# Attention scores as 64-row and 32-row products, and the second projection's first tiles prepared in the mLSTM

**Profile.** The page is one execution under the profiler, slowest core; times in us unless marked ns, Lnnn a source line. Parts: engine busy times, 40 slices in busy tenths (PEclk is TensorE's granted clock), DMA queues, the critical chain, the costliest instruction groups (busy, mean ns, idle before and its releaser), DMA issues. The chain is left out here.

```text
span 3549.6 us, 49528 instructions
## 1 busy us (share of the span) xinstructions
PE 3367.1 (95%) x18689; PEld 2323.6 (65%) x18689; DVE 1839.7 (52%) x2970; ACT 1114.0 (31%) x3015; POOL 696.9 (20%) x567
## 2 busy tenths in 40 slices
PE   6999999999989999989998899999999989799998
PEld 3555555555556777765554688887788879666665
DVE  3122222222235555545554785866858648577674
ACT  1121211212125555431110352543623355122221
POOL 0000000000020000000000554544444411333341
PEclk9999999999979999998999899999999998899999
DMA  8521212212164100005331454544445468765662
GB/s 286 186 73 57 80 58 77 76 56 74 46 170 107 50 22 22 18 13 193 110 116 49 125 152 124 147 128 125 130 130 165 123 188 215 210 181 156 172 180 62
DMA packets 422191, 412.61 MB, mean 116 GB/s; under 512 B 133300, under 2 KB 356960, under 8 KB 419808
## 3 DMA queue, kind: packets, MB, share of 16 engines
q1 hardware_dynamic: 374888, 366.78, 35.5%
q10 hardware_dynamic: 40232, 19.55, 2.2%
q0 software_dynamic: 6864, 23.47, 2.2%
HBM read 281.72 MB, written 128.01 MB: 115 GB/s over the span
## 5 line engine op out<-in xcount | busy, mean ns | idle before, releaser
L575 PE MATMUL a_bank<-k_big,a_hT 128*128 128x512 f32 x1024 | 444.9, 592 | 0.0
L2348 DVE SCALAR_TENSOR_TENSOR d_cv<-d_xb,k_wconv,d_cv 128x512 f32<-128x512 f32 (+1 forms) x288 | 386.3, 1354 | 11.6 <-ACT d_cv L2199 3.6
L575 PEld LDWEIGHTS a_bank<-k_big,a_hT 128*128 128x128 f32 x1024 | 192.1, 190 | 229.7 <-issue 229.6
L1099 PE MATMUL c_ps<-k_big,c_q 96*128 96x512 f32 (+3 forms) x576 | 236.5, 541 | 0.0
L3082 PE MATMUL r_bank<-k_w_next,r_mixT 128*128 128x512 f32 x512 | 231.9, 601 | 0.0
L1550 PE MATMUL m_bank<-m_w_out,m_mixT 128*128 128x512 f32 x512 | 223.8, 595 | 0.0
L1226 ACT ACTIVATE c_prob<-c_ps,c_negmax 128x1024 f32<-128x1024 f32 (+7 forms) x200 | 170.5, 856 | 51.4 <-DVE c_negmax L1305 33.2
L1308 DVE TENSOR_REDUCE c_part<-c_ps 128x1 f32<-128x1024 f32 (+8 forms) x136 | 129.0, 972 | 102.1 <-PE c_ps L1099 83.3
L1550 PEld LDWEIGHTS m_bank<-m_w_out,m_mixT 128*128 128x128 f32 x512 | 96.6, 191 | 115.8 <-issue 115.8
L1198 ACT ACTIVATE c_probT<-c_pst 128x512 f32<-128x512 f32 (+3 forms) x166 | 93.2, 562 | 243.5 <-PE c_pst L1112 242.9
L1112 PE MATMUL c_pst<-k_consts,c_prob 128*128 128x128 f32 x1124 | 164.1, 281 | 1.7 <-ACT c_probT L1198 1.0
(11 more groups left out here) (431 smaller groups left out, 6283.4 us busy)
## 6 DMA issues: line engine op xcount, KB each, us to landing
k_big<-in_c_w_in SPq DMA_DIRECT2D x64, 1024.0 KB, 6.0
k_n_kv<-scratch_qkv SPq DMA_DIRECT2D x17, 1024.0 KB, 5.4
scratch_qkv<-d_ts SPq DMA_DIRECT2D x64, 256.0 KB, 2.3
a_w_ada<-in_c_w_ada SPq DMA_DIRECT2D x16, 768.0 KB
l_kT<-scratch_g_kT SPq DMA_DIRECT2D x17, 512.0 KB, 5.3
l_qT<-scratch_g_qT SPq DMA_DIRECT2D x17, 512.0 KB, 6.1
k_n_kT<-scratch_g_kT SPq DMA_DIRECT2D x17, 512.0 KB, 6.0
r_qT<-scratch_g_qT SPq DMA_DIRECT2D x17, 512.0 KB, 7.7
```

The lines of the kernel that those rows point to most:

```text
L575: mm = nc.tensor.matmul(o[:n, 0:w], hT[u][:, k, :n], weights[:, k, at:at + w], start=(k == 0), stop=(k == KD - 1))
L1099: mm = nc.tensor.matmul(ps[:, o:o + e - a], q[k % 2][0:DQ, h, :], keys_of(DQ, h, a, e), start=True, stop=True)
L2348: ins = nc.vector.scalar_tensor_tensor(cv[e][:, 0:w], m[:, j:j + w], K["wconv"][:, j * NB + b:j * NB + b + 1], cv[e][:, 0:w], ALU.mult, AL ...
```

**Starting point.**

- median of three runs: 3552.37 us (3551.09 to 3552.77)
- profiled execution: 3551.16 us, span 3549.6 us
- TensorE matmul busy: 3367.1 us, 95%
- TensorE weight load busy: 2323.6 us, 65%
- VectorE busy: 1839.7 us, 52%
- ScalarE busy: 1114.0 us, 31%
- attention: about 1030 to 1570 us of the span
- mLSTM: about 1570 to 1937 us

**Reference program.**

```python
def block_attend(q, k, v, qpos, kpos):            # 8 heads, q and k of 64 + 32 (rotary) values, v of 64
    s = jnp.einsum('bqhd,bkhd->bhqk', q, k).astype(jnp.float32) * (q.shape[-1] ** -0.5)
    mask = (kpos // CHUNK)[None, :] <= (qpos // CHUNK)[:, None]        # CHUNK = 64
    p = jax.nn.softmax(jnp.where(mask, s, -jnp.inf), axis=-1).astype(v.dtype)
    return jnp.einsum('bhqk,bkhd->bqhd', p, v)
...
    k = jnp.concatenate([kv[..., :QK_NOPE],
                         jnp.broadcast_to(kr_all[:, :, None, :], (bsz, s_len, MLA_HEADS, QK_ROPE))], axis=-1)
...
        for layer in range(DEPTH):
            if layer % 2 == 0:
                shift, scale, gate = adaln(c, a_w_ada, a_b_ada)
                hn = rmsnorm(x, a_g_norm) * (1 + scale) + shift
                y, kv_new, kr_new, C1, n1, m1 = mla_mlstm_mixer(...)
            else:
                shift, scale, gate = adaln(c, c_w_ada, c_b_ada)
                hn = rmsnorm(x, c_g_norm) * (1 + scale) + shift
                y, conv1, S1 = gdn_mixer(...)     # begins with hn @ w_in
            x = x + gate * y
```

**Modification.** Scores: the 64 rows without position lie on the lower or the upper half of the partitions, by the parity of the key block; the query's 64 rows are there on both halves. The 32 rotary rows lie on one of four quarters, and the query's rotary rows on all four. Each unit's key blocks are dealt out to 2 banks (T up to 8) or to 4 banks (T over 8) in turn. One bank gets one 64-row product, the bank of the diagonal block a one-row product of 64 columns that adds the mask, and one 32-row product that accumulates the rotary part. The maximum and the exponential work on whole columns of banks at once, in one piece where T is a multiple of the number of banks, else in two. All of a unit's pieces are announced with its last product, and its first product waits for all banks that it writes. The loads of queries and keys are split accordingly, and go out from SyncE's queue.

Second projection: the modulation rows, the normalised and turned first four tiles (taken from the mLSTM's output while it is in SBUF) and their block differences are made in the mLSTM, at its tiles 1 to 7; they leave the prelude.

```diff
+        lanes = {t: 2 if tiles[t] <= 8 else 4 for t in order}
+        full = {t: tiles[t] // lanes[t] for t in order}
+        pieces = {t: 2 if t == TS or full[t] and tiles[t] % lanes[t] else 1 for t in order}
...
+                mine = (0, 1, 2, 3) if lanes[t] == 4 else ((0, 1), (0, 2), (1, 2))[s % 3] if 14 <= s < 4 * H else ((0, 1), (2, 3))[s % 2]
+                spots[s] = mine
+                split = [mine] if full[t] else []
+                split += [mine[0:tiles[t] % lanes[t]]] if tiles[t] % lanes[t] else []
+            before[s] = max(last_in.get(b, 0) for b in mine[0:tiles[t]])
...
+        def load_qR(eng, t, c):
+
+            for b in range(4):
+                eng.dma_start(qR[32 * b:32 * b + DR, 4 * c:4 * c + 4, :], sc["qT"][DN:DQ, 4 * c:4 * c + 4, t * P:(t + 1) * P]).then_inc(qR_in[c], 16)
...
+                if before[s]:
+                    pe.wait_ge(expd, before[s])
...
-                        e = b - P if b == keys[t] else b
-                        if e > a:
-                            mm = nc.tensor.matmul(ps[:, o:o + e - a], q[k % 2][0:DQ, h, :], keys_of(DQ, h, a, e), start=True, stop=True)
-                        if b > e:
-                            mm = nc.tensor.matmul(ps[:, o + e - a:o + b - a], q[k % 2][:, h, :], keys_of(MASKED, h, e, b), start=True, stop=True)
-                    mm.then_inc(scored, 1)
+                m = lanes[t]
+                some = [b for b in range(m) if b < tiles[t]]
+                count = {b: (tiles[t] - b + m - 1) // m for b in some}
+                for b in some:
+                    half = slice(64 * (b % 2), 64 * (b % 2) + DN)
+                    where = kN[half, h, b // 2:b // 2 + (m // 2) * (count[b] - 1) + 1:m // 2, :]
+                    nc.tensor.matmul(ps4[:, spots[s][b], 0:count[b] * P], q[k % 2][half, h, :], where, start=True, stop=False)
+                b = t % m
+                r, edge = 32 * QUAD[b], count[b] * P
+                nc.tensor.matmul(ps4[:, spots[s][b], edge - 64:edge], hide[r:r + 1, 0:P], hide[r:r + 1, P:], start=False, stop=False)
...
+                for b in sorted(some, key=lambda b: QUAD[b] % 2):
+                    rows_ = slice(32 * QUAD[b], 32 * QUAD[b] + DR)
+                    mm = nc.tensor.matmul(ps4[:, spots[s][b], 0:count[b] * P], qR[rows_, h, :], kR[rows_, 0:count[b], :],
+                                          start=False, stop=True)
+                mm.then_inc(scored, pieces[t])
...
# SyncE's queue, attention
+            sp.wait_ge(o_full, 5)
             load_group(2)
             load_group(3)
+            for p in range(5, NT):
+                next_qR(p, 0)
+                next_qR(p, 1)
+                next_q(p + 2)
...
# mLSTM, TensorE
+                if t == 1:
+                    turn_modulation()
+                if 0 <= t - 3 < FIRST_X:
+                    turn_x(t - 3)
...
# mLSTM, VectorE
+            def scale_x(k):
+                dve.wait_ge(c_squared, k + 1)
+                nc.vector.tensor_scalar(cxs[:, 1:2], cxs[:, 0:1], EPS, None, ALU.add).then_inc(c_mean, 1)
+                if k >= 1:
+                    done(dve, "hx1", k - 1)
+                dve.wait_ge(c_rstd, k + 1)
+                nc.vector.tensor_scalar(cxn[:, :], xo[k % 2][:, :], cxs[:, 2:3], None, ALU.mult).then_inc(c_scaled, 1)
...
# second projection, TensorE
-            pe.wait_ge(past_in, 48)
-            nc.tensor.transpose(tok[0][:, 1, 0:32], mrow[:, :], ident[0:32, 0:32])
+            pe.wait_ge(past_in, 16)
             nc.tensor.transpose(tok[0][:, 0, 0:3 * NB], prow[:, :], ident[0:3 * NB, 0:3 * NB]).then_inc(pastT, 1)
-            for k in range(4):
-                for h in range(2):
-                    x_half(k, h)
...
# second projection, VectorE
-            for k in range(4):
-                scale_x(k)
-                if k >= 1:
-                    turned_x(dve, False, k - 1, 1)
-            dve.wait_ge(mod_set, 2)
-            turned_x(dve, False, 3, 1)
-            differences(0)
```

More of the change, by code:

```diff
@@ L365, in load_pair, with first_blocks, block_place, block_differences @@
     eng.dma_start(pair_slot(K, i % C_RING), io["c_w_in"][:, c0:c0 + 2 * P].rearrange("(k p) n -> p k n", p=P)).then_inc(loaded, 16)
+C_HALF, C_HS = 2 * P, DEC // 2
+B11, B21, B22, T1, T2, T3, T4, B12 = range(8)
+def first_blocks(K):
+    at = C_RING * KD * 2 * P
+    return K["big"][:, at:at + 8 * 4 * (C_HALF + C_HS)].rearrange("p (s k n) -> p s k n", s=8, k=4)
+def block_place(h, t):
+    j = t % 4
+    return ((B11, B12) if h == 0 else (B21, B22))[j // 2], slice(j % 2 * P, (j % 2 + 1) * P)
+def block_differences(eng, part, ready, before):
+    for c, (out, one, two) in enumerate(((T1, B12, B11), (T2, B22, T1), (T3, B22, B12), (T4, B21, T2))):
+        if out in (T2, T4):
+            eng.wait_ge(ready, before + c - (out == T4))
+        eng.tensor_tensor(part(out), part(one), part(two), ALU.subtract).then_inc(ready, 1)
 def load_qkv(sp, sc, K, t, got):
@@ L859, in sem @@
             return nc.alloc_semaphore("c_" + name)
-        MASKED = DQ + 1
-        groups_kT = [key_group(K, g) for g in range(4)]
+        past_kT = [past_group(K, g) for g in range(2)]
+        kN = plain_keys(K)
+        kR = sb("kR", [P, 4, P])
+        qR = sb("qR", [P, H, P])
+        hide = sb("hide", [P, P + 64])
         new_kT = sb("new_kT", [DQ, H, DEC])
         v = sb("v", [P, NT + 1, H * DV])
-        q = [sb(f"q{u}", [MASKED, H, P]) for u in range(2)]
+        q = [sb(f"q{u}", [P, H, P]) for u in range(2)]
         prob = [sb(f"prob{u}", [P, SEQ]) for u in range(3)]
@@ L879, in attend @@
         s_keys_in = [sem(f"s_keys_in{h}") for h in range(2)]
-        first_keys_in, q_set, mask_set = (sem(n) for n in ("first_keys_in", "q_set", "mask_set"))
+        hide_set = sem("hide_set")
+        rope_in = [sem(f"rope_in{g}") for g in range(2)]
+        qR_in = [sem(f"qR_in{c}") for c in range(2)]
         s_vals_in = sem("s_vals_in")
@@ L929, in attend @@
         last_unit = {t: max(s for s in range(N) if units[s][0] == t) for t in order}
-        piece_no, group_no, parts_no, banks, before_bank = {}, {}, {}, {}, {}
-        last_in, n_part, nxt = [0] * 4, 0, 0
+        piece_no, group_no, parts_no, banks, before, spots = {}, {}, {}, {}, {}, {}
+        last_in, n_part, nxt = {}, 0, 0
         for s in range(N):
             t = units[s][0]
[L936 to L943, removed]
+            if t == TS:
+                mine = [(nxt + c) % 4 for c in range(3)]
+                nxt = (nxt + 3) % 4
+                split = [mine[:2], mine[2:]] if mine[0] < 3 else [mine[:1], mine[1:]]
+            else:
+                mine = (0, 1, 2, 3) if lanes[t] == 4 else ((0, 1), (0, 2), (1, 2))[s % 3] if 14 <= s < 4 * H else ((0, 1), (2, 3))[s % 2]
[3 more added lines that the diff above has]
+            before[s] = max(last_in.get(b, 0) for b in mine[0:tiles[t]])
             for i, some in enumerate(split):
@@ L955, in span, with piece, turned_at @@
         def span(s, i):
+            c0 = 512 * sum(len(banks[s, x]) for x in range(i))
+            return c0, min(c0 + 512 * len(banks[s, i]), keys[TS]), 512 * banks[s, i][0]
+        def piece(s, i):
             t = units[s][0]
-            c0 = 512 * sum(len(banks[s, x]) for x in range(i))
-            return c0, min(c0 + 512 * len(banks[s, i]), keys[t]), 512 * banks[s, i][0]
+            if t == TS:
+                c0, c1, o = span(s, i)
+                return ps[:, o:o + c1 - c0], prob[s % 3][:, c0:c1]
+            m, F, some = lanes[t], full[t], banks[s, i]
+            bank_ = ps4[:, some[0]:some[-1] + 1:max(some[-1] - some[0], 1) if len(some) == 2 else 1, :]
+            if F and i == 0:
+                return bank_[:, :, 0:F * P], prob[s % 3][:, 0:m * F * P].rearrange("p (b n) -> p b n", b=m)
+            r = len(some)
+            return bank_[:, :, F * P:(F + 1) * P], prob[s % 3][:, m * F * P:(m * F + r) * P].rearrange("p (b n) -> p b n", n=P)
+        def turned_at(s, j):
+            t = units[s][0]
+            if t == TS:
+                return j * P
+            m, F = lanes[t], full[t]
+            return (j % m * F + j // m) * P if j // m < F else j * P
         def all_exp(s):
@@ L993, in load_q @@
             t = order[k]
-            eng.dma_start(q[k % 2][0:DQ, :, :rows(t)], sc["qT"][:, :, t * P:t * P + rows(t)]).then_inc(q_in[k % 2], 16)
+            if t == TS:
+                for c in range(2):
+                    hs = slice(4 * c, 4 * c + 4)
+                    eng.dma_start(q[k % 2][0:DQ, hs, :DEC], sc["qT"][:, hs, SEQ:SEQ + DEC]).then_inc(q_in[k % 2], 16)
+                return
+            for half in range(2):
+                eng.dma_start(q[k % 2][64 * half:64 * half + DN, :, :], sc["qT"][0:DN, :, t * P:(t + 1) * P]).then_inc(q_in[k % 2], 16)
+        def load_qR(eng, t, c):
+            for b in range(4):
+                eng.dma_start(qR[32 * b:32 * b + DR, 4 * c:4 * c + 4, :], sc["qT"][DN:DQ, 4 * c:4 * c + 4, t * P:(t + 1) * P]).then_inc(qR_in[c], 16)
         @block.sync
```

(116 more changed lines are left out.)

151 lines of the change are left out of this document (95 added, 56 removed).

**Estimate beforehand.** Attention was taken as bound by TensorE. 3552 - 27 (saved slots) + 80 (wait) + 14 (score work) + 10 (loads) - 20 (prelude) + 7 (mLSTM) = 3616 us, taken as 3600, range 3550 to 3645.

**Effect.** New time over old: 1.0515, so slower.

The changed kernel takes 3735.04 us (median of three runs, 3733.93 to 3737.44) against 3552.37 us: ratio 1.0515, 95% interval 1.0501 to 1.0529. It is 183 us slower. The profiled execution has a span of 3732.1 us.

A forecast was written before the change was run, and what follows sets the result against it.

The forecast's parts named there:

- a wait of 1.4 us a unit will appear: Attention from T = 9: next unit's score waits for all exponentials; 1.4 us in 48 two-piece units, 80 us in all.
- Running halves and quarters side by side saves 34 us from T = 9, less 7 for the mask.: Attention scores from T = 9: four quarters together save 20 slots for 8 heads, 34 us, 7 going to mask products.
- Up to eight key blocks it costs 14 us, and late loads some 10.: Attention scores up to T = 8: odd-T slots 7 us, mask products 7; query loads behind key loads some 10.
- The prelude gives 20 us, the mLSTM takes 7.: Second projection's prelude credited 20 us, its DMA wait partly staying; mLSTM charged 7 us for 32 transposes and their waits.
- The way it could have been faster: Attention: chain hides behind TensorE's queue, only saved slots and prelude count, about 3520 us; faster by over 0.2%: chance 0.20.
- another 16 us, for waits that would overlap: The sum of 3616 us was taken as 3600, since part of the waits will overlap with copies and uncounted work.

The follow-up runs named there:

- run 96: Not a follow-up run: the words say that TensorE had run (executed) 96-row products at clock 0.50 in the kernel before the change; no time of its own.

**Why the forecast had the side right and the size wrong.**

The kernel became 183 us slower; the forecast's sum was 64 us slower, its final figure (3600 us) 48. T below is the number of 128-row key blocks that a query tile sees (T = t + 1 in tile t), and a score block the time from a unit's first score product to the next transpose.

The main cause that the runs isolate is a wait, and it makes about a third of the loss. With more than eight key blocks, a unit now fills all four PSUM banks (the buffers that TensorE writes its scores to), announces them only with its last product, and the next unit may not write before the whole maximum and exponential are done. TensorE stands still 61 us of the 460 us of query tiles 8 to 15, where it stood 3 of 381 before; 51.5 us of that are waits for the exponential. Shortening only the maximum in these tiles took 54 us off the changed kernel, and putting only this announcement and release into the old kernel, with its old products, added 90 us (3551 to 3641 us). Of the 183 us, 79 lie in these tiles.

The forecast had this wait. The step that failed is the rest: it priced everything up to eight key blocks at 24 us (14 for the score work, 10 for late loads) and had no term for the clock, and there 97 us were lost, in longer score blocks (by an estimate some 48 us in the 56 units that can be compared) and with TensorE at half clock for 85 us longer. The second failed term is the 27 us that the split products were to save; they cost 4.

Point by point:

- **"TensorE bounds attention, and a wait of 1.4 us a unit will appear."** Right in its mechanism, and somewhat too large. The forecast summed the chain (maximum, combining, exponential) against the transposes and values that hide it, and charged 80 us. The waits for the exponential are 51.5 us. Counted wider, from the start of the product before to the start of the next score, the gap grew from 0.11-0.20 us to medians of 0.7 to 1.35 us, about 62 us over 64 units. With the 4 us of longer score blocks that leaves some 13 of the 79 us; among them are a wait of 3.3 us for a load of rotary keys and 4.8 us in which transposes waited for copies. The gap is least where the unit has one piece (0.72 at T = 12, 0.86 at T = 16) and most with two (1.35 at T = 15), as forecast.
- **"Running halves and quarters side by side saves 34 us from T = 9, less 7 for the mask."** This term was wrong: it measured +4 us, not -27. Summed over T = 9 to 16 a score block takes 22.1 us after and 21.6 before, times 8 heads. The products do run side by side. In the trace of T = 16 the eight instructions of the 64-row products start in four pairs, and without the mask the eight of 32 rows take 1.14 us, where one by one they would take 3.4 us (8 times the 0.43 us between two such starts before). But the plan for it, four steps for the pairs and two for the quarters at 0.43 us each, is 2.56 us, and the score block took 3.19: 0.2 us is the mask product (shown by leaving it out), and 0.43 us lies beside the three changes from 128 to 64 to 32 to 128 rows, where four of the steps between starts take 0.53 us instead of 0.43. The forecast put those changes at nothing, and the mask at 0.1 us. The Trainium skill, TensorEngine Tiling (Array Packing), Key Properties, says that a change of tiling mode drains the TensorE; the 0.1 to 0.2 us at each change agrees with that, though no run took the changes away alone. The Trainium skill, TensorE: Matmul & The Clock Gate, Measured speedup vs the span model, gives 3.07 times for four products of 32 rows and 512 columns; here it was 3.0 times (3.4 over 1.14 us, an estimate, as no run took them one by one).
- **"Up to eight key blocks it costs 14 us, and late loads some 10."** This was the largest miss: tiles 0 to 7 with the sample grew by 97 us, 66 up to the sample and 31 in tiles 4 to 7. In tiles 4 to 7 the score block is 0.5 to 0.8 us longer (1.14 to 1.90 us at T = 5), 20 us in 32 units; the forecast counted slots and a mask of 0.1 us, where the mask alone is 0.2 and the changes of rows come on top. In tiles 0 to 2 the score block grew at the same half clock: from 0.4-0.6 to 1.87 us at T = 1, 1.02 to 1.88 at T = 2, 1.44 to 2.73 at T = 3, by an estimate from these numbers some 28 us in 24 units. One load of rotary queries held TensorE for 6.1 us at tile 4.
- **The clock was not in the sum at all.** Before, the granted clock rose to 1.00 (2.4 GHz) at 1062 us, in tile 2, after TensorE had run 96-row products at 0.50 (1.2 GHz). After the change it stayed at 0.50 up to 1149 us, when the sample's 96-row products began, though TensorE was busy for 95 to 98% of tiles 1 to 3. With the early products on all 128 rows, same number and same columns, the clock was 1.00 from 1061 to 1129 us at 66 to 81% busy, and the kernel was 22 us faster. So the rows of the products decided over the clock in tiles 2 and 3. What the lower clock cost was not run by itself: that kernel also gave up the pairs, moved two loads forward and met 12.5 us of waits for the exponential. With only the 64-row products widened the clock came to 1.00 at 1062 us too, for a moment, and again at 1100 us. It is not a matter of narrow rows alone: with the one-row mask products left out and all others as narrow as in the changed kernel, the clock came to 1.00 at 1126 us, in tile 3. Which property of the products decides stays open. Leaving out the mask made this stretch 15 us shorter (147 to 132), of which by an estimate 13 are its own time (0.41 to 0.43 us in the units of tiles 0 to 3, at half clock). How the 66 us of the stretch divide between longer score blocks, clock and waits was not run.
- **"The prelude gives 20 us, the mLSTM takes 7."** The prelude gave 10.5 us and the mLSTM took 17.3. The kernel with the moved work alone, and the old attention, took 3554.7 us against 3551.5, so the move gained nothing. The wait for the first load stayed (15.2 before, 16.5 us after), because another load stood beside the one that was moved. In the mLSTM, TensorE waits 10.1 us in three places for VectorE's copies of the turned tiles, which the kernel before doesn't have, and the clock falls to 0.50 there three times, for 3 to 7 us.
- **The way it could have been faster** needed the chain to be hidden. It wasn't, and with the maximum shortened, and most of the wait gone, the kernel is still 129 us slower than before, so the products would not have won even then.

The misses add up: 73 us too little up to T = 8 (97 against 24), 31 for the saved products, less 5 in what was charged to the rest of tiles 8 to 15, and 20 for the moved work: 119 us on top of the 64 us that the forecast summed. That its sum was lowered by another 16 us, for waits that would overlap, went the wrong way; most of those waits came.

**What to carry to other kernels.**

Before a matmul is split to run on parts of the array, ask what releases its PSUM banks: here one common release cost more (90 us when put alone into the old kernel) than the split was hoped to save (34 us). Count a split product by its instructions and its changes of row shape, not by its slots: 0.2 us for a 64-column mask and 0.43 us beside three changes took most of the 0.89 us that the slots promised at T = 16 (3.45 to 2.56; it became 3.19), and at T = 5 the split block was the longer one (1.90 us against 1.14). And in a stretch that begins at half clock, look at the granted clock beside the busy share; here a busy TensorE on narrow rows stayed there for 85 us longer.

**What the runs showed of the hardware.**

- TensorE 95 to 98% busy with products of 64, 32 and 1 rows, between 128-row transposes, stayed at clock 0.50 for over 100 us (1042 to 1146 us); with 128-row products in the same places it rose to 1.00 at 66 to 81% busy. Without the one-row products it rose to 1.00 at 1126 us, among products of 64 and 32 rows. In tiles 8 to 15 the narrow products, beside more transposes and values, did not bring the clock down (0.99).
- Two 64-row products on different halves and banks start together (within 0.01 us), and so do four 32-row products on four quarters when no mask product stands between them; with it, the fourth starts 0.25 us later. With six such steps of 0.43 us the score block of T = 16 should take 2.56 us and took 2.99 without the mask; the difference lies beside its three changes of rows. A product of one row and 64 columns cost 0.2 us at full and 0.4 us at half clock.
